# Routing tile by tile, a first gather in two column blocks, and a first expert buffer handed back in quarters

### What does this kernel compute?

```python
logits = (xt @ w_router + b_router).astype(jnp.float32)
top_logit, top_e = lax.top_k(logits, TOP_K)
top_w = jax.nn.softmax(top_logit, axis=-1)
...
def expert_block(args):
    tok, e = args
    xb = x_pad[tok]
    w1 = lax.dynamic_index_in_dim(w_gate_up, e, 0, keepdims=False)
    ...
    return swiglu_clamped(xb @ w1 + b1) @ w2 + b2
```

### Which lines change?

- The routing's squares, sums and roots, its logits and its top four are taken for each tile of 128 tokens by itself. VectorE takes the squares of the first 512 columns; ScalarE had taken all. VectorE copies both late pairs of transposed chunks; ScalarE had copied one.
- Tile 0 of the normalised tokens (`h2`) is scaled by GpSimd, tile 1 by ScalarE, which had scaled both.
- The first expert's gather is made in two blocks of 256 columns, each in its own PSUM bank, copied, transposed and scaled by itself. The one-hot matrix is made in two halves.
- The transposes of the scatter matrix of the first expert go from ahead of the first expert's matmuls to behind its first chunk (`prepared`).
- The first half of the first expert's buffer is handed back in two quarters, each with a load of its own.

Semaphore declarations are left out below.

```diff
--- before.py
+++ after.py
@@ -400,7 +404,7 @@
         TB_YA, TB_MERGED = 8, 10
 
 
-        SS_X, SS_MEM, SS_V, SS_X2, SS_X2SUM, SS_QK, SS_SUM, SS_MAX = 0, 2, 4, 6, 10, 16, 80, 88
+        SS_X, SS_MEM, SS_V, SS_X2, SS_X2SUM, SS_QK, SS_SUM, SS_MAX = 0, 2, 4, 6, 12, 16, 80, 88
 
         def stat_r(h, t):
             return rstd[:, SS_SUM + 2 * (h % 4) + t:SS_SUM + 2 * (h % 4) + t + 1]
@@ -443,8 +447,8 @@
                 elif b == 5:
                     sp.wait_ge(tb_done, TB_MERGED + 4)
                 elif b == 6:
-                    sp.wait_ge(x_sum, 1)
-                    sp.wait_ge(logits_done, 1)
+                    sp.wait_ge(x_sum, 2)
+                    sp.wait_ge(part_done, 2)
                 elif b == 7:
                     sp.wait_ge(step_done, STEPS)
                 else:
@@ -490,8 +494,13 @@
             def second_round(m):
                 b = chunk_buffer(m)
                 for half in range(2):
+                    a = slice(CHUNK * half, CHUNK * (half + 1))
+                    if m == PAIRS and half == 0:
+                        sp.wait_ge(quarter_free, 1)
+                        a = slice(0, CHUNK // 2)
+                        sp.dma_start(pair(b)[:, a], src_early(m)[:, a]).then_inc(quarter_in, 16)
+                        a = slice(CHUNK // 2, CHUNK)
                     sp.wait_ge(ring_free, 2 * (m - PAIRS) + half + 1)
-                    a = slice(CHUNK * half, CHUNK * (half + 1))
                     sp.dma_start(pair(b)[:, a], src_early(m)[:, a]).then_inc(pair_full[b], 16)
 
             def loads_of(turn, r):
@@ -597,6 +606,13 @@
                 a = slice(512 * half, 512 * (half + 1))
                 nc.gpsimd.tensor_tensor(merged_nat[:, :, a], merged_nat[:, :, a], gates[1][:, :, a],
                                         ALU.add).then_inc(pool_added, 1)
+
+            pool.wait_ge(x_rstd, 1)
+            pool.wait_ge(step_done, STEPS)
+            for half in range(2):
+                a = slice(512 * half, 512 * (half + 1))
+                nc.gpsimd.tensor_scalar(by_chunks(h2[:, 0, a]), by_rows(x3[:, 0, a]),
+                                        rstd[:, SS_X2SUM:SS_X2SUM + 1], None, ALU.mult).then_inc(h2_done, 1)
 
 
         @block.scalar
@@ -782,37 +798,38 @@
             nc.scalar.activation(stat[:, 5:6], eps[:, :], ACT.Sqrt)
 
 
-            def x_square(n, t):
-                nc.scalar.activation(junk[:, 1024 * n + 512 * t:1024 * n + 512 * (t + 1)],
-                                     x3[:, t, 512 * n:512 * (n + 1)], ACT.Square,
-                                     accum_out=ss[:, SS_X2 + 2 * t + n:SS_X2 + 2 * t + n + 1]).then_inc(x_ss, 1)
+            def part_square(t, a, b, col):
+                nc.scalar.activation(junk[:, 1024 + 512 * t + a:1024 + 512 * t + b], x3[:, t, 512 + a:512 + b],
+                                     ACT.Square, accum_out=ss[:, SS_X2 + col:SS_X2 + col + 1]).then_inc(x_ss, 1)
+
+            def token_root(t):
+                act.wait_ge(x_sum, t + 1)
+                a = slice(SS_X2SUM + t, SS_X2SUM + t + 1)
+                nc.scalar.activation(rstd[:, a], ss[:, a], ACT.Sqrt, bias=eps[:, 0:1], scale=1.0 / D).then_inc(x_root, 1)
+
+            def parts_out(t):
+                act.wait_ge(part_done, t + 1)
+                copy(logit_sb[:, t * P:(t + 1) * P], pp[1][:, 512 * t:512 * t + P]).then_inc(part_out, 1)
 
             group_is_out(act, OUT_GROUP)
             for m in range(2):
                 batch_out((h2T[:, 2 * m:2 * m + 2, :], 0, 512, None))
-            for t in range(NT):
-                x_square(0, t)
             act.wait_ge(x_added, 1)
-            x_square(1, 0)
+            part_square(0, 0, 512, 1)
+            token_root(0)
             batch_out((h2T[:, 4:8, 0:P], 0, 512, None))
+            parts_out(0)
             act.wait_ge(x_added, 2)
-            x_square(1, 1)
-            batch_out((h2T[:, 4:6, P:2 * P], 0, 256, None))
-            def parts_out(t):
-                act.wait_ge(part_done, t + 1)
-                copy(logit_sb[:, t * P:(t + 1) * P], pp[1][:, 512 * t:512 * t + P]).then_inc(part_out, 1)
-
-            parts_out(0)
-            act.wait_ge(x_sum, 1)
-            nc.scalar.activation(rstd[:, SS_X2SUM:SS_X2SUM + NT], ss[:, SS_X2SUM:SS_X2SUM + NT], ACT.Sqrt,
-                                 bias=eps[:, 0:1], scale=1.0 / D).then_inc(x_root, 1)
+            part_square(1, 0, 256, 4)
+            act.wait_ge(x_added, 3)
+            part_square(1, 256, 512, 5)
             parts_out(1)
-            act.wait_ge(x_rstd, 1)
-            for t in range(NT):
-                for half in range(2):
-                    a = slice(512 * half, 512 * (half + 1))
-                    copy(by_chunks(h2[:, t, a]), by_rows(x3[:, t, a]),
-                         scale=rstd[:, SS_X2SUM + t:SS_X2SUM + t + 1]).then_inc(h2_done, 1)
+            token_root(1)
+            act.wait_ge(x_rstd, 2)
+            for half in range(2):
+                a = slice(512 * half, 512 * (half + 1))
+                copy(by_chunks(h2[:, 1, a]), by_rows(x3[:, 1, a]),
+                     scale=rstd[:, SS_X2SUM + 1:SS_X2SUM + 2]).then_inc(h2_late, 1)
 
             def tokens_out(e, r):
                 act.wait_ge(gathered, e + 1)
@@ -834,7 +851,12 @@
                 act.wait_ge(hT_done, e + 1)
                 copy(hT_sb, ps_hT).then_inc(hT_out, 1)
 
-            tokens_out(0, 0)
+            act.wait_ge(gather_first, 1)
+            copy(xn[:, 0:256], ps_x[:, 0:256]).then_inc(xn_first, 1)
+            act.wait_ge(gathered, 1)
+            copy(xn[:, 256:512], ps_hT[:, 256:512]).then_inc(xn_out, 1)
+            act.wait_ge(st_done, 1)
+            copy(scatter[0], ps_s[:, 0:NT * P]).then_inc(st_out, 1)
             act.wait_ge(top_done, 1)
             for t in range(NT):
                 last = nc.scalar.activation(e_exp[:, t, :], ext[:, t, 0:E], ACT.Exp, bias=stat[:, t:t + 1])
@@ -1068,7 +1090,6 @@
                 return last
 
             def logit_sums(t):
-                pe.wait_ge(part_out, t + 1)
                 return mm(pp[1][:, 512 * t + 256:512 * t + 256 + E], logit_sb[:, t * P:(t + 1) * P], fold[:, :],
                           start=True, stop=True)
 
@@ -1083,9 +1104,9 @@
                                   h2[:, t, 512 * half:512 * (half + 1)], start=(t == 0), stop=(t == NT - 1))
                 return last
 
-            def token_transposes():
-                for c in range(4):
-                    last = nc.tensor.transpose(ps_x[:, P * c:P * (c + 1)], xn[:, P * c:P * (c + 1)], ident[:, :])
+            def token_transposes(cs=range(4), bank=ps_x):
+                for c in cs:
+                    last = nc.tensor.transpose(bank[:, P * c:P * (c + 1)], xn[:, P * c:P * (c + 1)], ident[:, :])
                 return last
 
             def scatter_transposes():
@@ -1102,9 +1123,9 @@
             def x_chunk(kc):
                 return P * (kc % 4) + SLOTS * (kc // 4)
 
-            def up_mms(k, half, b):
+            def up_mms(k, half, b, cs=(0, 1)):
                 w = cube(pair(b), 4)
-                for c in (2 * half, 2 * half + 1):
+                for c in (2 * half + c for c in cs):
                     kc = 4 * k + c
                     for bank, col in ((ps_gate, 0), (ps_up, F)):
                         for side in range(2):
@@ -1159,14 +1180,21 @@
             def up_chunks(turn, r, between):
                 e = turn * TURN + r
                 for k in range(UP_CHUNKS):
-                    if k == 0 and isinstance(e, int) and e == 0:
-                        pe.wait_ge(xg_first, 1)
-                    else:
+                    first = isinstance(e, int) and e == 0 and k == 0
+                    if not first:
                         pe.wait_ge(xg_out, e + 1)
                     m = chunk_at(r, k) if not (isinstance(e, int) and e == 0) else k
+                    if isinstance(turn, int) and turn == 0 and m == PAIRS:
+                        pe.wait_ge(quarter_in, 16)
                     pe.wait_ge(pair_full[chunk_buffer(m)], chunk_fills(turn, m))
                     for half in range(2):
-                        up_mms(k, half, chunk_buffer(m)).then_inc(ring_free, 1)
+                        if first:
+                            pe.wait_ge((xg_first, xg_out)[half], 1)
+                        cs = (0, 1)
+                        if isinstance(e, int) and e == 0 and k == 0 and half == 0:
+                            up_mms(k, half, chunk_buffer(m), (0,)).then_inc(quarter_free, 1)
+                            cs = (1,)
+                        up_mms(k, half, chunk_buffer(m), cs).then_inc(ring_free, 1)
                     if k == 0 and between:
                         between()
 
@@ -1235,24 +1263,28 @@
             logit_parts(0, range(KC)).then_inc(part_done, 1)
             pe.wait_ge(x_added, 2)
             tile_transposes(1, (4, 5))
+            pe.wait_ge(x_added, 3)
             tile_transposes(1, (6, 7))
             logit_parts(1, range(KC // 2))
```

(146 more changed lines are left out.)

### What did one profiled run look like?

The page is one execution under the profiler, slowest core; times in us unless marked ns, Lnnn a source line. Parts: engine busy times, 40 slices in busy tenths (PEclk is TensorE's granted clock), DMA queues, the critical chain, the costliest instruction groups (busy, mean ns, idle before and its releaser), DMA issues.

```text
span 1168.5 us, 13000 instructions
## 1 busy us (share of the span) xinstructions
PE 1120.8 (96%) x5295; PEld 524.8 (45%) x5295; DVE 405.4 (35%) x624; ACT 243.3 (21%) x421; POOL 33.8 (3%) x44
## 2 busy tenths in 40 slices
PE   8999999999999999999999999999999999999997
PEld 7888788863333333333333333333333333333333
DVE  5766655751233222222222222222222222222223
ACT  6757566451011001000000000000000000000000
POOL 1001330200000000000000000000000000000000
PEclk9999999999999999999999999999999999999999
DMA  9653357789999999999999999999999999999996
GB/s 369 231 216 144 144 214 302 290 360 404 387 434 430 430 432 431 429 431 432 434 431 431 431 431 433 433 432 432 432 433 433 431 431 432 431 432 434 431 422 242
DMA packets 22750, 449.27 MB, mean 384 GB/s; under 512 B 2848, under 2 KB 4000, under 8 KB 6080
## 3 DMA queue, kind: packets, MB, share of 16 engines
q1 hardware_dynamic: 22576, 448.82, 91.1%
q10 hardware_dynamic: 144, 0.02, 0.0%
HBM read 447.78 MB, written 1.05 MB: 384 GB/s over the span
## 4 chain that ended last, share of the span: by engine, by line
PE 58%; DMA 38%; DVE 1%; ACT 1%; issue 1%; SPq 0%; DVEq 0%
DMA ring_b<-in_w_gate_up 27%; PE psum L1111 20%; PE psum L926 15%; PE psum L1127 11%; DMA ring_a<-in_w_gate_up 7%; DMA ring_b<-in_w_down_l 4%; PE psum L1082 3%; PE psum L1148 2%; DMA ring_a<-in_w_in_p 1%; PE psum L1088 1%; PE psum L1100 1%; PE psum L899 1%; PE psum L1093 1%; ACT stage_r L605 1%; PE psum L1119 1%
## 5 line engine op out<-in xcount | busy, mean ns | idle before, releaser
L1111 PE MATMUL psum<-ring_b,buffers 128*64 128x512 f32 x1632 | 371.7, 609 | 26.1 <-DMA ring_b<-in_w_gate_up 25.5
L1111 PEld LDWEIGHTS psum<-ring_b,buffers 128*64 128x64 f32 x1632 | 123.0, 139 | 250.2 <-issue 239.3
L1127 PE MATMUL psum<-ring_b,buffers 128*64 128x512 f32 x800 | 177.4, 595 | 0.7 <-DMA ring_b<-in_w_down_p 0.7
L1661 DVE SCALAR_TENSOR_TENSOR x_sb<-psum,wgt,x_sb 128x1024 f32<-128x1024 f32 x62 | 78.7, 1270 | 216.8 <-PE psum L1148 216.8
L926 PE MATMUL psum<-stage_r,model_r 128*128 128x512 f32 x576 | 139.1, 396 | 1.3 <-DVE stage_r L1438 1.0
L831 ACT ACTIVATE buffers<-buffers 128x512 f32<-128x512 f32 x32 | 20.1, 630 | 530.8 <-DVE buffers L1653 530.8
L926 PEld LDWEIGHTS psum<-stage_r,model_r 128*128 128x128 f32 x576 | 106.8, 188 | 26.5 <-issue 2.8
L1438 DVE TENSOR_TENSOR stage_r<-ring_a,stage_r 128x1024 fp32r<-128x1024 f32 x71 | 88.7, 1267 | 42.3 <-ACT stage_r L605 42.2
L1111 PE MATMUL psum<-ring_a,buffers 128*64 128x512 f32 x416 | 95.5, 613 | 8.2 <-DMA ring_a<-in_w_gate_up 8.2
L1127 PEld LDWEIGHTS psum<-ring_b,buffers 128*64 128x64 f32 x800 | 55.3, 137 | 104.5 <-issue 104.5
L1653 DVE TENSOR_SCALAR buffers<-psum 128x512 f32<-128x512 f32 x32 | 22.1, 691 | 216.5 <-PE psum L1111 216.5
(11 more groups left out here) (197 smaller groups left out, 710.6 us busy)
## 6 DMA issues: line engine op xcount, KB each, us to landing
ring_b<-in_w_gate_up SPq DMA_DIRECT2D x43, 4096.0 KB, 39.5
ring_b<-in_w_down_p SPq DMA_DIRECT2D x23, 4096.0 KB, 40.0
ring_a<-in_w_gate_up SPq DMA_DIRECT2D x12, 4096.0 KB, 38.8
ring_b<-in_w_gate_up SPq DMA_DIRECT2D x16, 2048.0 KB, 10.7
ring_a<-in_w_in_p SPq DMA_DIRECT2D x11, 2048.0 KB, 7.7
ring_a<-in_w_down_p SPq DMA_DIRECT2D x5, 4096.0 KB, 40.1
ring_a<-in_w_br_p SPq DMA_DIRECT2D x3, 2048.0 KB, 8.2
ring_b<-in_w_down_p SPq DMA_DIRECT2D x3, 2048.0 KB, 10.0
```

What stands on the lines that cost most here:

```text
L1111: last = mm(bank[SLOTS * side:SLOTS * (side + 1), :], xg[:, x_chunk(kc):x_chunk(kc) + SLOTS], w[:, c, col + 512 * side:col + 512 * (side + ...
L1127: last = mm(ps_y[SLOTS * half:SLOTS * (half + 1), :], hT_sb[:, P * c + SLOTS * k:P * c + SLOTS * (k + 1)], w[:, c, 512 * half:512 * (half ...
L1661: v.scalar_tensor_tensor(x3[:, t, :], src, wgt[:, bass.ds(e + E * t, 1)], x3[:, t, :], ALU.mult, ALU.add).then_inc(summed, 1)
```

### How fast was the old version?

| | |
|---|---|
| time, median of 3 runs | 1168.61 us (1168.54 to 1168.71) |
| the profiled execution, its time | 1170.27 us |
| its span | 1168.5 us |
| PE busy | 1120.8 us (96%) |
| VectorE (DVE) busy | 405.4 us (35%) |
| ScalarE (ACT) busy | 243.3 us (21%) |
| GpSimd (POOL) busy | 33.8 us (3%) |
| chain that ended last, by engine | PE 58%, DMA 38%, DVE 1%, ACT 1% |
| bytes moved | 449.27 MB, mean 384 GB/s |

### What was predicted before the run?

It took TensorE to set the pace where the change acts. Transposes 0.4 plus stall 3.5 less earlier start 1.85 gave 2.05 us, plus 0.5 for clock and GpSimd: 1171.2 us, range 1169.0 to 1173.2.

### Did it help?

The kernel needs nearly the same time, 0.35% more.

The changed kernel takes 1172.25 us, median of 7 (1170.38 to 1173.75), beside 1168.59 us (1167.86 to 1169.36) for the kernel before: a ratio of 1.0035, with a 95% interval of 1.0025 to 1.0044. It is slower by 3.7 us. The one traced execution of it is the fastest of the seven (1170.38 us, span 1168.2), and that of the kernel before was slower than its median, so the spans of the two traces (1168.2 and 1168.5 us) don't show the difference. It has to be read in the stretch where the change acts.

What follows compares the result with a forecast made beforehand.

Steps and rivals of the forecast that it cites:

- The order of the wait, and its size: Behind the first expert's first chunk: 0.4 us of transposes, then TensorE stalls about 3.5 us for ScalarE's copy, table load, exponentials and VectorE.
- The earlier start: At the first expert: per-tile routing (about 0.8 us) and half the 1.94 us gather hidden start it 1.85 us before 259.35.
- TensorE sets the pace here: Up to the third expert's first chunk: TensorE's arrival there counts; an earlier quarter buffer only lengthens the stream's gap at 316 to 317.
- A shift there moves the end by as much: Behind the third expert's first chunk: loads run without a gap, so its 2.05 us delay reaches the end in full.
- The clock: Behind the long stall: the granted clock may fall and slow the next chunk; 0.5 us for that and GpSimd scaling late.
- The sum: At the third expert's first chunk and the end: 0.4 + 3.5 - 1.85 = 2.05 us later, with 0.5 us added.
- The way to a time that is not slower: Table load runs ahead of the wait, hiding the stall; the stream keeps about 2.9 us from the earlier quarter, to 1165.7 us.

### Why was the prediction right, and where a term was mis-sized?

The main cause of the 3.7 us is one wait that the change makes. It moves the transposes of the first expert's scatter matrix behind the first expert's first chunk of matmuls. ScalarE's copy of that matrix comes ahead of its exponentials in program order, so the exponentials, and the routing weights behind them, can't begin until that chunk is done, and TensorE's next instructions are the transposes of those weights. TensorE waits for 3.46 us. So it reaches and ends the third expert's first chunk 2.40 us later, in spite of a first expert that starts 1.49 us earlier, and the weight load that waits for that chunk's buffer goes out 2.40 us later, at 317.10 us instead of 314.70. I call that the hand-over below. With this move alone made in the kernel before, TensorE waits 3.46 us and the kernel takes 1174.31 us against 1168.46; with this move alone undone in the changed kernel there is no such wait and it takes 1167.50 us.

- *The order of the wait, and its size.* I had TensorE wait 3.5 us for ScalarE's copy, its table load, its exponentials and VectorE's work on the weights, behind 0.4 us of transposes, all summed from durations of the kernel before. The trace has 3.46 and 0.44. (VectorE's part, from 260.2 to 261.31 us, I took as 1.15 us; it is 1.11.) The Trainium skill, page "PSUM — Partial Sum Buffer", section "Engine vs sequencer instructions", says that ScalarE's, VectorE's and GpSimd's queues are strict first in, first out. The trace agrees: ScalarE stood 8.11 us before a copy, with the exponentials behind it that had all they needed. The Trainium skill, page "ScalarE: Activation LUTs", section "What ACT_TABLE_LOAD costs", gives 1283 ns for the load and about 2.66 us for the whole switch with a drain. By an estimate from the page's sum the wait would have been about 1.4 us longer than it was. Here the load took 1.28 us, began 0.02 us behind the copy, and the exponential began 0.02 us behind it, so the measured 1.3 us is what counts.
- *The earlier start.* I took the first expert to start 1.85 us earlier; it was 1.49. My two parts, 0.8 us in the vector chain and half of the 1.94 us gather, add up to 1.77 and not to 1.85. The gather began 0.60 us earlier instead of 0.8, and the way from the gather's start to the first expert's was shortened from 3.88 to 2.99 us, by 0.89 instead of 0.97. This term was 0.36 us too large.
- *TensorE sets the pace here, and what an earlier load of the first buffer's first quarter gains is lost again.* This held. The weight stream was 2.1 us ahead at 264 to 268 and 2.1 us behind 20 us later: it fell short again at 272 to 276 us (258 GB/s) and at 284 to 288 (205), when it had caught up with TensorE. The load behind the third expert's first chunk went out 2.40 us later than before (I had 2.05), and it followed TensorE's arrival in every kernel run: 1.23 us earlier with the transposes put back, 2.28 later with the wait filled by 13 idle matmuls. With the quarter load taken out it came 1.70 us later than in the changed kernel's first trace, and the clock explains that.
- *A shift there moves the end by as much.* This held in the main and not to the tenth. The stream stayed 1.7 to 2.5 us behind as far as 1150 us. TensorE's wait for a load that ended at 1107.92 us in the kernel before ended 1.13 us later in the first trace of the changed kernel, where the shift had been 2.40, and 4.10 us later in the second, where it had been 4.87. Where the rest went is not shown.
- *The clock: the term that was mis-sized.* I gave 0.5 us to a possible fall of the clock and to GpSimd, which now scales the first tile of tokens, together. GpSimd cost nothing: it was done 1.9 us ahead of the gather. The granted clock fell to half, 1.2 GHz, in three of the four traces that hold the 3.46 us wait, and stayed at 2.4 GHz in the fourth, the first trace of the changed kernel. Where it fell it delayed TensorE by 1.70 us in one trace, and by 2.55 us in another beside the same kernel with the wait filled. In the two traces with idle matmuls in the wait, 13 or 26, it did not fall. That filling keeps it up is likely from these six traces, not certain. The Trainium skill, page "TensorE: Matmul & The Clock Gate", section "Part 1: The HAM clock gate (the "warmup" mystery)", says of a kernel's start that one and the same kernel differs from run to run in how many matmuls run slow, by the phase of the monitor. The same is seen here in mid-kernel: the two traces of the changed kernel have 7.09 and 9.42 us for the same chunk.
- *The sum.* I had 2.05 us for the hand-over and 0.5 for the rest. The hand-over is 2.40 us in the trace, and a fall of the clock adds 1.70 to 2.55 us at the third expert where it comes. Measured at the end are 3.7 us, inside the predicted range and 1.05 us above its centre. That the clock makes up the part above 2.40 is not shown. With the wait filled by 13 matmuls the clock did not fall and the load went out 2.28 us late, yet the median is 3.38 us above the kernel before (95% interval 1.75 to 4.21); unfilled, beside it, 4.34 us. So 0.96 us goes with the filling and 1.1 us is left that neither term explains, and both are within the spread of the runs. The size of the clock's part stays open.
- *The way to a time that is not slower that I named* did not come about. It wanted the table load to run ahead of the wait, and the load began 0.02 us behind the scatter copy; and it wanted the stream to keep its early lead, which was gone by 284 to 288 us.

### What carries over to other kernels?

When work is moved on one engine, follow what waits for it on the others in their program order: here a copy that nobody needed early held up, behind it in ScalarE's queue, the exponentials that TensorE needed next. Leave the source of such a copy where it was, which is what gave 1167.50 us here, or move the copy behind what it would block, which was not run. A stream that soon catches up with the engine that frees its buffers, as here within 20 us, keeps nothing of an earlier first load. And a new wait of TensorE can cost more than its length: look at the granted clock behind it, in more than one trace.

### What did the runs show of the hardware?

The clock also falls later, where the weight stream sets the pace. From about 580 us on TensorE waits there up to 2.06 us for a load, and six to nine times in an execution the chunk behind such a wait takes 8.78 us instead of 7.09. Mostly that is hidden, as the waits that follow are shorter by about as much. Near the end it isn't. In the kernel with the wait filled by 13 matmuls, timeline:

```profile
...
1109.82 8.78 PE L1132 MATMUL psum<-ring_b,buffers 128*64 128x512 f32 x32 [1.87 <-DMA ring_b<-in_w_gate_up]
...
1130.40 7.09 PE L1132 MATMUL psum<-ring_a,buffers 128*64 128x512 f32 x32
...
```

In the first trace of the changed kernel, at the same place:

```profile
...
1109.05 7.09 PE L1132 MATMUL psum<-ring_b,buffers 128*64 128x512 f32 x32 [1.88 <-DMA ring_b<-in_w_gate_up]
...
1128.57 7.09 PE L1132 MATMUL psum<-ring_a,buffers 128*64 128x512 f32 x32 [0.57 <-DMA ring_a<-in_w_gate_up]
...
```

The slow chunk is 1.69 us longer. It swallows the later wait of 0.57 us (1130.40 has no bracket), and 1.06 us of it is left: 20.58 us from row to row against 19.52. Behind that TensorE waits for no load in either, so the 1.06 us stays in the span. It is a part of the difference between 1170.7 and 1168.2 us, though both issued the load behind the third expert's first chunk within 0.12 us of each other. So where the last fall lands is a likely source of a part, about 1 us, of the 2 to 3 us by which executions of one kernel differ here; that was read from the traces, not tested. It is not the only one: the traced execution of the kernel before, which took 1170.27 us against a median of 1168.59, waited near its end for two loads, 0.67 us at 1143.64 and 0.30 us at 1153.48, that no other trace shows.
